# Reordering the input projections and ScalarE's work of a hybrid decoder step

**Profiler page.** The page is one execution under the profiler, slowest core; times in us unless marked ns, Lnnn a source line. Parts: engine busy times, 40 slices in busy tenths (PEclk is TensorE's granted clock), DMA queues, the critical chain, the costliest instruction groups (busy, mean ns, idle before and its releaser), DMA issues.

```text
span 403.5 us, 7727 instructions; the slowest of 8 cores (401.2 to 403.5 us)
## 1 busy us (share of the span) xinstructions
PE 388.2 (96%) x3135; PEld 373.8 (93%) x3135; DVE 177.7 (44%) x409; ACT 145.1 (36%) x310; POOL 77.8 (19%) x132
## 2 busy tenths in 40 slices
PE   8789999999999899998999999999999999999993
PEld 8689999999998899987698989999999999999993
DVE  1695647783024672324742302323566666630002
ACT  2864214432278513331542216035333333331110
POOL 1165431486002370010000003610000000000001
PEclk9999999999999999999999999999999999999998
DMA  7997011071029665668564548888889999988961
GB/s 217 291 270 241 1 54 52 3 209 54 0 58 278 195 208 153 185 64 262 186 210 152 162 156 253 275 264 293 273 284 283 294 284 294 290 290 284 282 189 54
DMA packets 25578, 79.15 MB, mean 196 GB/s; under 512 B 4836, under 2 KB 7016, under 8 KB 25416
## 3 DMA queue, kind: packets, MB, share of 16 engines
q1 hardware_dynamic: 25112, 77.93, 63.0%
q0 software_dynamic: 288, 0.53, 0.5%
q10 hardware_dynamic: 144, 0.21, 0.1%
HBM read 77.43 MB, written 1.23 MB: 195 GB/s over the span
## 4 chain that ended last, share of the span: by engine, by line
PE 87%; ACT 5%; DMA 3%; DVE 2%; issue 1%; POOLq 0%; SPq 0%; POOL 0%; ACTq 0%
PE ps_pj L581 37%; PE ps_pj L989 10%; PE ps_pj L563 8%; PE ps_pj L565 7%; PE ps_pj L564 7%; PE ps_aux L569 5%; PE ps_pj L923 3%; PE ps_pj L914 3%; DMA x_in<-in_xT 3%; PE ps_y L569 2%; PE ps_aux L744 1%; PE ps_st L569 1%; PE ps_aux L833 1%; DVE w_lo L1322 1%; ACT w_hi L1024 1%
## 5 line engine op out<-in xcount | busy, mean ns | idle before, releaser
L581 PE MATMUL ps_pj<-h_own,w_raw 128*128 128x134 f32 (+1 forms) x672 | 84.3, 280 | 3.4 <-ACT zs L1091 1.4
L581 PEld LDWEIGHTS ps_pj<-h_own,w_raw 128*128 128x128 f32 x672 | 80.0, 189 | 6.1 <-issue 5.9
L581 PE MATMUL ps_pj<-h,w_raw 128*128 128x134 f32 x704 | 81.0, 277 | 0.0
L581 PEld LDWEIGHTS ps_pj<-h,w_raw 128*128 128x128 f32 x704 | 80.8, 189 | 0.0
L563 PE MATMUL ps_pj<-h_hi,w_hi 128*128 128x344 f32 (+1 forms) x160 | 52.0, 325 | 3.9 <-DVE w_lo L1322 2.2
L565 PE MATMUL ps_pj<-h_hi,w_lo 128*128 128x344 f32 (+1 forms) x160 | 50.5, 315 | 0.0
L564 PE MATMUL ps_pj<-h_lo,w_hi 128*128 128x344 f32 (+1 forms) x160 | 50.4, 315 | 0.0
L989 PE MATMUL ps_pj<-acts,w_raw 128*128 128x134 f32 x352 | 40.7, 277 | 0.0
L989 PEld LDWEIGHTS ps_pj<-acts,w_raw 128*128 128x128 f32 x352 | 40.5, 189 | 0.0
L1220 ACT ACTIVATE cvt<-up,pv 128x134 f32<-128x134 f32 x44 | 21.9, 498 | 51.4 <-DVE up L1659 51.4
L563 PEld LDWEIGHTS ps_pj<-h_hi,w_hi 128*128 128x128 f32 x160 | 30.1, 188 | 5.5 <-DVE w_lo L1322 2.8
(11 more groups left out here) (273 smaller groups left out, 547.9 us busy)
## 6 DMA issues: line engine op xcount, KB each, us to landing
w_raw<-in_wstream SPq DMA_DIRECT2D x132, 512.0 KB, 5.5
x_in<-in_xT SPq DMA_DIRECT2D x6, 688.0 KB, 9.6
w_raw<-in_w_v SPq DMA_DIRECT2D x1, 1056.0 KB, 11.2
cst<-in_cst SPq DMA_DIRECT2D x1, 540.0 KB, 9.8
x<-in_x_own SPq DMA_DIRECT2D x1, 536.0 KB, 6.1
out_y<-h SPq DMA_DIRECT2D x1, 335.0 KB
sel_in<-in_sel SPq DMA_DIRECT2D x1, 294.8 KB
wsT<-in_wsT SPq DMA_DIRECT2D x1, 256.0 KB, 5.5
```

Source lines behind the costliest of these rows:

```text
L581: last = mm(dst, raw_of(g)[:, k, :], x[:, k, :], start=k == 0, stop=k == KD - 1)
```

**Timings so far.**

| what | value |
|---|---|
| time, median of 3 runs (lowest to highest) | 404.68 us (404.34 to 404.76) |
| the profiled execution: its own time, its span | 405.32 us, 403.5 us |
| TensorE busy over the span | 388.2 us (96%) |
| ScalarE busy over the span | 145.1 us (36%) |
| granted TensorE clock from 111 to 155 us | 1.00 in every stretch of 4 us |
| TensorE matmul busy from 111 to 155 us | 41.60 of 44.00 us |
| ScalarE table loads from 112 to 137 us | ten, of 1.28 us each |
| ScalarE drains c 0 and makes its first tap | 118.99 to 119.99 us |

**Reference program.**

```python
h = rmsnorm(x, w['norm1_g'])
proj = h @ w['w_in']
a_uv, pool_in, qkv, f_raw, z, xbc, dt_raw, gate_raw = jnp.split(proj, split_points, axis=-1)

u, va = jnp.split(jax.nn.gelu(a_uv), 2, axis=-1)
va = rmsnorm(va, w['cm_norm_g'])
y_a = u * chunk_spatial_mix(va, w['cm_ws'], w['cm_b']).astype(adt)
...
logf = jax.nn.log_sigmoid((f_raw + w['fox_bf']).astype(f32))
...
xbc_act = jax.nn.silu(causal_dwconv(xbc_ext, w['ssd_conv_w'], w['ssd_conv_b'])).astype(f32)
xs, bm, cm = jnp.split(xbc_act, [SSD_WIDTH, SSD_WIDTH + SSD_GROUPS * SSD_STATE], axis=-1)
dt = jax.nn.softplus((dt_raw + w['ssd_dt_bias']).astype(f32))
a = -jnp.exp(w['ssd_a_log'].astype(f32))
y_s, h_last = ssd_chunked(xs * dt[..., None], dt * a, bm, cm, h0)
y_d = rmsnorm(y_s * jax.nn.silu(z.astype(f32)), w['ssd_norm_g']).astype(adt)
```

**Modification.** The two u blocks come ahead of the two z blocks. On ScalarE the Silu of xbc block 3 moves from c 0 into the V tokens; the two Gelus of va become one instruction over both blocks behind va 1; the Silus of both c blocks come behind z 1. The step `fdt` moves from behind z 0 to behind c 1, so that on VectorE it stands ahead of the drain of va 1; GpSimd's part of it becomes a step `tot` behind va 1. `vsum` stays behind u 1, which now stands two places behind va 1 instead of four, and `kc` moves behind z 0. The load of `sel_in` keeps its place in the list.

```diff
 GROUPS = [("k", 0), ("k", 1), ("xbc", 0), ("xbc", 1), ("xbc", 2), ("xbc", 3), ("v",), ("va", 0), ("c", 0), ("c", 1),
-          ("va", 1), ("z", 0), ("z", 1), ("u", 0), ("u", 1), ("pool", 0), ("pool", 1), ("q", 0), ("q", 1)]
+          ("va", 1), ("u", 0), ("u", 1), ("z", 0), ("z", 1), ("pool", 0), ("pool", 1), ("q", 0), ("q", 1)]
...
-STEPS_AT = {GI["va", 1]: [("vsq",)], GI["z", 0]: [("fdt",)], GI["u", 0]: [("kc", 0), ("kc", 1)], GI["u", 1]: [("vsum",)],
-            GI["q", 0]: [("suffix",)], GATE0: [("rows", 0), ("rows", 1), ("rows", 2), ("vt", 0), ("vt", 1)],
+STEPS_AT = {GI["c", 1]: [("fdt",)], GI["va", 1]: [("vsq",), ("tot",)], GI["u", 1]: [("vsum",)],
+            GI["z", 0]: [("kc", 0), ("kc", 1)], GI["q", 0]: [("suffix",)], GATE0: [("rows", 0), ("rows", 1), ("rows", 2), ("vt", 0), ("vt", 1)],
...
-            if kind == ("z", 0):
+            if kind == ("u", 0):
 
                 prj_filled(sp, ("va", 1))
                 sp.dma_start(sel_in[:, :], a["sel"]).then_inc(sem("ld_sel"), 16)
...
                 sig(sc.activation(fd[0][:, j, :], prj(job)[:, 256:VW], ACT.Copy, scale=scale), prj_free(job))
+                if n == 3:
+                    xbc_silu(3)
...
-        def va_gelu(b):
-            prj_drained(act_e, ("va", b))
-            sig(sc.activation(va[:, b, :], va[:, b, :], ACT.Gelu_apprx_tanh), "va_act")
-
         def vsq_step():
-            act_e.wait_ge(sem("va_act"), 2)
+            for b in range(2):
+                prj_drained(act_e, ("va", b))
+            sig(sc.activation(va[:, :, :], va[:, :, :], ACT.Gelu_apprx_tanh), "va_act")
+            act_e.wait_ge(sem("va_act"), 1)
             sig(sc.activation(vsq[:, :, :], va[:, :, :], ACT.Square), "va_sq")
...
             elif kind[0] == "c":
-                if kind[1] == 0:
-                    xbc_silu(3)
                 c_block(kind[1])
+            elif kind[0] == "z":
+                evacuate(kind, zs[:, kind[1], :], O, ACT.Silu)
                 if kind[1] == 1:
                     c_silu(0)
-            elif kind[0] == "z":
-                if kind[1] == 0:
                     c_silu(1)
-                evacuate(kind, zs[:, kind[1], :], O, ACT.Silu)
-            elif kind[0] == "va":
-                va_gelu(kind[1])
             elif kind[0] == "u":
                 evacuate(kind, u[:, kind[1], :], O, ACT.Gelu_apprx_tanh)
...
-        steps = {"xb": near_xw, "fdt": totals}
+        steps = {"xb": near_xw, "tot": totals}
```

**Outcome.** The kernel now needs 6.9% more time.

The changed kernel took 433.12 us (median of six executions, 432.4 to 459.7) against 404.72 us (404.34 to 406.17) for the kernel before: a ratio of 1.0691 with an interval of 1.0662 to 1.072. The forecast was 404.9 us. On which chip it was taken is not on record.

A forecast was written before the change was run, and what follows sets the result against it. The prediction took TensorE to bound the stretch from 111 to 155 us: a new 2.8 us wait less 2.3 us gained, some 0.5 us slower or nearer 0.2, giving 404.9 us, no change, range 403.9 to 406.0.

The forecast's parts named there:

- the two old waits: TensorE idles 1.44 us before the first pool block and 0.87 us before q 1; removing both gains 2.3 us.
- The rival that the forecast named: q 1 still waits 0.87 us while the new wait is paid in full: 406.0 us; slower by over 0.2%: 0.22.
- a new wait ahead of `vsum`: TensorE reaches `vsum` at about 125.2 us, Square is ready at 128.0: a wait of about 2.8 us.
- The forecast's chain: Before `vsum`: c 1 full at 119.0 us, scan starts 122.2, scan terms end 126.3, va 1 drain, Gelu and Square end 128.0.
- the loads off the path: Four table loads saved on ScalarE, said to be off the path once the wait is VectorE's.
- the scan terms ahead of the drain of va 1: VectorE drains va 1 only behind the scan terms, 4.1 us from first Exp to last term, so Square comes later.
- the sum: Over the whole stretch, 2.8 us of new wait less 2.3 gained: some 0.5 us slower, nearer 0.2 walked block by block.
- the later stages keep their pace: The stages behind this stretch keep their pace, being TensorE's own; no size given.

**Why the prediction failed.**

The forecast was 404.9 us, no change; the measurement was 433.12 us against 404.72.

Of these 28.4 us some 25 (433.12 less 408.24, the time of the same kernel on another occasion) lie in one stretch: from about 138 to 301 us TensorE's granted clock was 0.81, between its two levels, on all eight cores. Two traces of the changed kernel, this one and one with a clock of 1.00 there, are level at 145 us (145.13 and 145.57 us for one instruction of ScalarE) and 23.84 us apart at 307 us (307.38 and 283.54). What set the 0.81 off is not settled, as told below.

What the change itself costs is a pause of TensorE, and the clock that TensorE loses behind it. Ahead of `vsum`, the matmuls that sum the squares of va, TensorE stands still for 3.58 us, and behind that its granted clock is 0.50 (1.2 GHz) for 3.4 us on most cores and for 6.8 us on some; in the first measurement it was 3.4 us on all eight. On a chip where nothing else disturbed the clock, that made the change 3.7 us slower, 408.24 us against 404.58 (0.9%). The kernel with fifteen unused matmuls in the pause, and everything else as in the change, took 405.33 us there at a clock of 1.00. So 2.9 of the 3.7 us go with the lost clock. The slowest core there fits it: TensorE worked at half the pace from its restart at 128.9 to about 134.8 us, 5.9 us, which by estimate is 2.9 us of work lost.

**That the two old waits would go: right.** The forecast said that the 1.44 us of waiting for z 1 and the 0.87 us for pool 0 vanish. Both are gone from TensorE's waits after the change. They are gone beside a new pause of 3.58 us, though; in the order without that pause, with the scan terms put back behind va 1, TensorE waited 1.34 us for the drain of u 0. The rival that the forecast named, that q 1 still waits 0.87 us for a pool drain, did not come.

**That a new wait ahead of `vsum` would take their place: right, and sized too small.** The forecast gave 2.8 us, because VectorE now drains va 1 only behind the scan terms; it was 3.58. The term that was missing is ScalarE's table load of 1.28 us for the Gelu of va. The forecast's chain has no load in it, and it called the loads off the path. In the kernel before, the load for the Gelu of va 0 did run ahead of its wait, at 112.65 us, in a step that waits once; in the changed step, which waits for both blocks, it begins at 125.85 us, after a wait of 2.58 us for the drain of va 1. The rest of the chain came sooner than forecast (va 1 was drained at 125.8 us, not at 126.7), so the error of the pause is smaller than the load that was left out. With a Gelu of one column ahead of the wait the load ran early, the pause fell to 2.3 us, and the kernel took 405.58 us against 404.35.

**That the cause lies in the scan terms ahead of the drain of va 1: right.** With the scan terms put back behind va 1, `vsum` did not wait at all.

**That the sum is some 0.2 to 0.5 us: not contradicted.** With the pause filled with matmuls, so that only the time of the chain counts, the change cost 0.75 and 1.0 us by the medians of two measurements (405.33 against 404.58, and 405.35 against 404.35), 0.5 and 0.6 us by their ratios (1.0012 and 1.0015), and both intervals reach 1.00.

**That the later stages keep their pace: wrong, and this is the step that failed.** The forecast treated 2.8 us of pause as 2.8 us, and the work behind it as TensorE's own. It had looked at the clock of the kernel before from 111 to 155 us on the slowest core, where it is 1.00 and the longest pause is 1.44 us, and gave a pause twice as long no price beyond its length. Measured, the matmuls behind the pause ran at half the clock for 3.4 to 6.8 us. The Trainium skill says of the clock in "TensorE: Matmul & The Clock Gate", Part 1: "the default state is throttled, and activity releases the throttle". The traces agree: with TensorE idle the clock was 0.50 behind the pause, and with unused matmuls in the same time it was 1.00. The pause alone, 3.83 us added to the kernel before, brought 0.50 as well, and 409.11 us against 404.58; so the new order is not needed for it.

The trace of the kernel before had this already, early in the span and on other cores than the slowest. Ahead of its projections TensorE waits for VectorE there (`h_lo`): 2.91 us on core 1, 2.08 on core 4 and 1.85 on core 2, and behind it the clock was 0.50 for 6.8 us on core 1 and for 3.4 us on the other two. The five cores with pauses of at most 1.5 us kept 1.00. This is core 1, the end of its pause and a stretch behind it:

```profile
12.02 0.62 PE L563 MATMUL ps_pj<-h_hi,w_hi 128*128 128x344 f32 x1 [2.91 <-DVE h_lo L1330]
```

```profile
14.00:16.00 2.00, 2.00 (x9) 2.00 (x8) 1.78 (x4) 2.00 (x4) 0.00 (x0) 0.50 0.95 297
```

**What stays open: the 0.81.** In the first measurement all six executions of the changed kernel had it, on some pairs of cores or on all, and the six of the kernel before had not. On two chips the changed kernel never had it in eleven later executions, although pause and restart were the same; whether one of them is the chip of the first measurement is not known. On a third chip both kernels ran at mean clocks of 0.86 to 0.96 in every execution, 437.29 us against 431.72. A pause of 3.83 us in the kernel before did not bring the 0.81 in eight executions. And it came without any such pause: the kernel before took 466.22 us once, with the four cores of one die at mean clocks of 0.81 to 0.87, and 428.08 us once, with one pair of cores at 0.93, and the changed kernel with the pause filled took 425.77, 444.15 and 470.8 us in three of 20 executions. So the pause is neither needed for it nor enough, and the restart behind the pause as its trigger in the first measurement is a guess that no run bears out. Why it came there in six executions of six is open. The Trainium skill tells in "TensorE: Matmul & The Clock Gate", Part 1, of a peak-current limiter that takes a whole die to 13/16 of the clock, which is 0.8125, once a third core of that die runs dense matmuls. The level agrees with the 0.81 here; the condition does not, since eight cores kept 1.00 through the same work in most executions on two chips, and where cores lost it, it was a whole die in some executions and one pair of a die in others.

**What to carry to other kernels.**

A wait on TensorE has two prices, its length and the clock behind it: ask of every new pause whether it is longer than the pauses at which the traces, on all cores and not the slowest alone, show the clock holding. In the first 150 us of the ten traces here that were not taken on the third chip, no pause up to 1.69 us lowered the clock, 17 of 29 pauses between 1.8 and 2.6 us did, and 41 of 43 from 2.8 to 3.84 us did. When a step moves ahead of another on an in-order engine, follow that engine to the next thing that TensorE needs from it, and look up on which side of the wait each table load falls. Before a large loss is explained, run the same kernels again and on another chip: 25 of the 28 us here did not come back on two chips.

**What the runs showed of the hardware.**

- The clock does not come back with the first matmul. Behind the pauses of 3.58 and 3.83 us, on 40 cores of five traces, it was 0.50 for 3.4 us on 28, for 6.8 us on ten, and stayed at 1.00 on two, although TensorE worked without a gap from its restart on. It can fall within the pause or behind it: in one execution core 5 had 0.50 from 127.8 us, ahead of its restart at 128.9 us, and core 7 only from 130.0 us, 1.3 us behind its own.
- The three cores with 6.8 us were the slowest in the profile of the changed kernel at 408.24 us (406.2 to 406.4 us, the other five 403.9 to 405.4).
- The same pause does not do the same to all cores: 2.30 us halved the clock of core 3 and 2.29 us left that of core 4 at 1.00, in one execution. In the two profiles of the changed kernel at 408.24 and 407.52 us, one core of eight kept 1.00 through the pause of 3.58 us.
- A granted clock of 0.81 came on pairs of cores, for example 425.7 and 426.0 us on cores 2 and 3 beside 399.9 to 401.6 us on the other six, or on a whole die, for example 450.4 to 464.4 us on cores 4 to 7 beside 401.3 to 402.3 us on the other four. In the profile of the first measurement it lasted from about 138 to 301 us and then ended while TensorE went on without a gap.
